# Moving a two-block decoder kernel's modulation pieces out of the second block's mixers and into its feed-forwards, on one core

**Profiler page.** One profiled execution on the slowest core, in us unless ns is written; L12 is line 12 of the kernel. 1 busy time (PEld: TensorE's weight loads), 2 busy tenths in 40 slices (PEclk: granted clock), 3 DMA queues, 4 the chain that ended last, 5 costly groups with the idle time before them and its releaser, 6 DMA issues.

```text
span 2521.2 us, 43390 instructions
## 1 busy us (share of the span) xinstructions
PE 2340.5 (93%) x18326; PEld 2243.6 (89%) x18326; DVE 1737.3 (69%) x2795; ACT 1205.6 (48%) x1858; POOL 368.9 (15%) x362
## 2 busy tenths in 40 slices
PE   1999979998999899999899989999998999898998
PEld 1998979998999899998899978999997999778997
DVE  4775768877676878767776677766877754675444
ACT  2454445545444365454444445434644544455443
POOL 1020030001010210010410114002001300203001
PEclk9999989998999899999899999999999999999999
DMA  7664867675566757764377534775732665332552
GB/s 290 217 216 161 279 223 267 250 267 201 184 211 231 261 216 301 276 231 151 132 286 284 201 118 150 281 283 189 264 137 101 250 218 178 120 104 96 189 186 82
DMA packets 74108, 522.30 MB, mean 207 GB/s; under 512 B 8214, under 2 KB 8250, under 8 KB 12730
## 3 DMA queue, kind: packets, MB, share of 16 engines
q1 hardware_dynamic: 73914, 519.53, 57.2%
HBM read 518.45 MB, written 1.05 MB: 206 GB/s over the span
## 4 chain that ended last, share of the span: by engine, by line
PE 82%; DVE 9%; DMA 3%; ACT 3%; POOL 1%; issue 1%; SPq 0%; POOLq 0%; DVEq 0%; ACTq 0%
PE banks_b L466 16%; PE banks_b L467 16%; PE banks_b L468 16%; PE banks_a L610 5%; PE banks_a L612 5%; PE banks_a L611 5%; PE banks_b L501 2%; PE banks_b L502 2%; PE banks_b L503 2%; DVE w L1800 2%; PE banks_b L484 2%; PE banks_b L485 2%; PE banks_b L490 1%; DMA raw<-in_w_ada 1%; DVE raw L1817 1%
## 5 line engine op out<-in xcount | busy, mean ns | idle before, releaser
L1800 DVE TENSOR_TENSOR w<-raw,w 128x1024 fp32r<-128x1024 f32 (+1 forms) x716 | 835.2, 1208 | 412.5 <-ACT w L1227 412.2
L466 PE MATMUL banks_b<-h,w 128*128 128x256 f32 x3208 | 924.1, 288 | 21.5 <-POOL h L2577 9.4
L467 PE MATMUL banks_b<-h,w 128*128 128x256 f32 x3208 | 913.3, 285 | 0.0
L468 PE MATMUL banks_b<-h,w 128*128 128x256 f32 x3208 | 913.1, 285 | 0.0
L1227 ACT ACTIVATE w<-raw 128x1024 fp32r<-128x1024 f32 (+1 forms) x716 | 693.3, 1017 | 349.5 <-PE banks_a L612 102.1
L466 PEld LDWEIGHTS banks_b<-h,w 128*128 128x128 f32 x3208 | 621.2, 194 | 29.1 <-issue 15.8
L467 PEld LDWEIGHTS banks_b<-h,w 128*128 128x128 f32 x3208 | 621.6, 194 | 3.0 <-issue 2.9
L468 PEld LDWEIGHTS banks_b<-h,w 128*128 128x128 f32 x3208 | 621.3, 194 | 0.0
L1817 DVE CUSTOM_DVE_ANT_0 raw<-raw,c_rows 128x1024 f32<-128x1024 f32 x288 | 376.6, 1344 | 38.2 <-DMA raw<-in_w_ada 21.1
L610 PE MATMUL banks_a<-y,w 128*128 128x256 f32 x1056 | 300.6, 285 | 1.7 <-DVE w L1800 1.7
L612 PE MATMUL banks_a<-y,w 128*128 128x256 f32 x1056 | 299.6, 284 | 0.0
(11 more groups left out here) (370 smaller groups left out, 3289.3 us busy)
## 6 DMA issues: line engine op xcount, KB each, us to landing
raw<-in_ada_w SPq DMA_DIRECT2D x96, 1024.0 KB, 4.9
raw<-in_ffn_in SPq DMA_DIRECT2D x88, 1024.0 KB, 4.9
raw<-in_w_ada SPq DMA_DIRECT2D x48, 1024.0 KB, 5.0
raw<-in_w_up SPq DMA_DIRECT2D x44, 1024.0 KB, 5.0
raw<-in_ffn_out SPq DMA_DIRECT2D x44, 1024.0 KB, 4.9
raw<-in_w_in SPq DMA_DIRECT2D x40, 1024.0 KB, 4.9
raw<-in_w_mg SPq DMA_DIRECT2D x24, 1024.0 KB, 4.9
raw<-in_w_down SPq DMA_DIRECT2D x22, 1024.0 KB, 4.9
```

What stands on the lines that cost most here:

```text
L466: pe.e.matmul(out, w[:, k, 0, c], act[:, k0 + k, 0, :], start=(k == 0), stop=False)
L467: pe.e.matmul(out, w[:, k, 0, c], act[:, k0 + k, 1, :], start=False, stop=False)
L468: m = pe.e.matmul(out, w[:, k, 1, c], act[:, k0 + k, 0, :], start=False, stop=(k == kts - 1))
L1800: dve.e.tensor_tensor(lo, raw, hi.bitcast(F32), ALU.subtract).then_inc(*up("dve_w_lo", t, z))
```

**Old kernel.**

- time, median of 3 runs: 2517.44 us (2515.46 to 2518.27)
- the profiled execution: 2523.0 us, span 2521.2 us, mean granted clock 0.967
- TensorE (PE) busy: 2340.5 us, 93%
- VectorE (DVE) busy: 1737.3 us, 69%
- ScalarE (ACT) busy: 1205.6 us, 48%
- DMA: 522.30 MB, mean 207 GB/s
- modulation passes, L1817: 288, 376.6 us, mean 1344 ns
- rests of weights, L1800: 716, 835.2 us, mean 1208 ns
- chain that ended last: PE 82%, DVE 9%, DMA 3%, ACT 3%

**Task.**

```python
def second_block(x, c, positions, ada_w, ada_b, ...):
    cond = jax.nn.silu(c.astype(F32_2))
    ...
    for i in range(DEPTH_2):          # 4 layers: mLSTM, sliding window, HGRN, differential attention
        mod = jnp.einsum('bd,sde->sbe', cond, ada_w[i]) + ada_b[i][:, None, :]
        shift, scale, gate = jnp.split(mod, 3, axis=-1)
        h = x * (1 + scale[0][:, None]) + shift[0][:, None]
        y = mixer_i(h, ...)
        x = layer_norm(DEEPNORM_ALPHA * x + (1 + gate[0][:, None]) * y, ln_g[i, 0], ln_b[i, 0])
        h = x * (1 + scale[1][:, None]) + shift[1][:, None]
        y = swiglu(h, ffn_w_in[i], ffn_w_out[i])
        x = layer_norm(DEEPNORM_ALPHA * x + (1 + gate[1][:, None]) * y, ln_g[i, 1], ln_b[i, 1])
    return x
```

**Change tried.**

`pace()` now adds a rate of its own to a running count of due pieces, in place of counting calls. In the feed-forwards f = 1 to 5 each call adds 0.6 instead of 0.5. In the four mixers of the second block and in their output projections there is no call any more; only `ahead`, which splits the weights, stays. The hybrid mixers and f = 0 keep 0.5. The `ada_until` calls stay as they are.

```diff
 RAW, PARTS, AHEAD = 3, 3, 2
-ADA_AHEAD, ADA_RATE = 7, 0.5
+ADA_AHEAD, ADA_RATE, ADA_RATE_FFN = 7, 0.5, 0.6
 ARENA = 10760
 HD = P ** -0.5
 MOD = [0, 48, 96, 144, 192, 240]
...
         def vector_program(eng):
             dve = Program(eng)
-            state = {"rounded": 0, "ada": 0, "pieces": 0, "rope": 0}
+            state = {"rounded": 0, "ada": 0, "ada_due": ADA_AHEAD, "rope": 0}
...
-            def pace():
-                state["pieces"] += 1
-                while state["ada"] < len(TODO) and state["ada"] < ADA_AHEAD + ADA_RATE * state["pieces"]:
+            def pace(rate=ADA_RATE):
+                state["ada_due"] += rate
+                while state["ada"] < len(TODO) and state["ada"] < state["ada_due"]:
                     ada_step()
...
-            def piece_begins(*tag):
-                pace()
+            def piece_begins(*tag, rate=ADA_RATE):
+                pace(rate)
                 ahead(*tag)
...
             def out_project(tag, norm):
                 norm.columns()
                 for c in range(4):
-                    if c < 3:
+                    if c < 3 and tag[0] == "wo":
                         pace()
                     ahead(*tag, c)
...
             def ffn(f, l, conv, norm, need):
+
+                rate = ADA_RATE if f == 0 else ADA_RATE_FFN
                 if conv:
                     for i in range(2):
                         dve.e.memset(Ffn.u[i][:, :, 0:2], 0.0).then_inc(*up("dve_step", "conv_edge", f, i))
                 for i in range(N_UP):
                     s = Ffn.s[i % 3]
-                    piece_begins("up", f, i)
+                    piece_begins("up", f, i, rate=rate)
...
-                    piece_begins("gt", f, i)
+                    piece_begins("gt", f, i, rate=rate)
...
                     if 1 <= i < N_UP - 1:
-                        piece_begins("dn", f, i - 1)
+                        piece_begins("dn", f, i - 1, rate=rate)
                     if f == 0 and i in (SETUP_AT, SETUP_AT + 2):
                         (setup if i == SETUP_AT else setup_lam)()
                 ada_until(*need)
...
@@ -2304,14 +2306,14 @@
                 q = Mlstm
                 for kind in ("mq", "mk"):
                     for j in range(2):
-                        piece_begins(kind, j)
+                        ahead(kind, j)
                 ahead("mnar")
...
                 def v_piece(j):
-                    piece_begins("mv", j)
+                    ahead("mv", j)
                     evict_tm(q.v, j, "mv", j)
...
                     if 5 <= i < 9:
-                        piece_begins("mg2", i - 5)
+                        ahead("mg2", i - 5)
                     if 7 <= i < 11:
...
                 def q_piece(j):
-                    piece_begins("sq", j)
+                    ahead("sq", j)
...
                 for j in range(4):
-                    piece_begins("hf", j)
+                    ahead("hf", j)
...
-                piece_begins("hq", 0)
-                piece_begins("hq", 1)
+                ahead("hq", 0)
+                ahead("hq", 1)
                 turned(0)
                 turned(1)
-                piece_begins("hq", 2)
+                ahead("hq", 2)
                 turned(2)
                 turned(3)
-                piece_begins("hq", 3)
+                ahead("hq", 3)
                 for j in range(4):
-                    piece_begins("hg", j)
+                    ahead("hg", j)
                 dve.wait_ge(*landed("in_const3"))
                 for i in range(12):
                     if i < 4:
-                        piece_begins("hv", i)
+                        ahead("hv", i)
...
                 def piece(n, j):
-                    piece_begins(("dq", "dk", "dv")[n], j)
+                    ahead(("dq", "dk", "dv")[n], j)
```

**Forecast.** The prediction took TensorE to bound the kernel where the added work goes. Savings of 2.3 + 2.4 + 4.5, about 9 us, against 1 us for busier feed-forwards, led to 2509.5 us, within 2503 to 2517.

**After the run.** The edit hardly moved the run time (-0.37%).

The kernel after takes 2510.22 us (median of 6 runs, 2508.02 to 2512.86), where the kernel before took 2519.01 us (median of 6 runs beside them). The ratio is 0.9963, interval 0.9953 to 0.9973: 8.8 us, 0.37% faster. The prediction said 2509.5 us within 2503 to 2517.

A forecast was written before the change was run, and what follows sets the result against it.

The forecast's parts named there:

- One pair of passes on mLSTM's chain: In the mLSTM mixer, two VectorE passes ahead of its reciprocals lie on the chain; moving them saves 1.13 + 1.14 us.
- One pair on the window mixer's chain: At the window mixer's head, two VectorE passes ahead of its first weights lie on the chain: 1.23 + 1.14 us.
- HGRN's wait of 5.0 us nearly gone: Among HGRN's gate projections, TensorE's one 5.0 us wait on VectorE's lower weight half nearly goes, saving 4.5 us.
- 1 us lost in the busier feed-forwards: Feed-forwards have room; about 7 us more VectorE work each over 190 us, 28 in the fourth, costs 1 us.
- The pieces: Mixers drop some 7, 4 and 9 modulation pieces; four feed-forwards take about 3, 3, 3 and 11 more, deadlines met.
- The sum: Over the whole kernel, savings of 2.3 + 2.4 + 4.5, about 9 us, against 1 us lost.
- The strongest way to the other side: Delayed weights in the second feed-forward and 3 to 5 us waits outweigh the gain: about 2524 us; slower, chance 0.08.

**Why the prediction was right.**

The predicted time, 2509.5 us, lay 0.7 us from the measured 2510.22, and the mechanism, VectorE's modulation passes that delay TensorE in mixers, was right. Its terms were not: the gains in mLSTM and HGRN were put too small, that in the window mixer too large and the loss in the feed-forwards too small. These errors nearly cancelled, which is luck. The saving forecast was 8 us from a kernel before of 2517.44; measured were 8.8 us, from 2519.01.

**The main cause.** Of the 8.8 us that the change saves, the larger part comes from one modulation piece: the one that stood ahead of the first weight of the HGRN mixer. With that one piece put back into the kernel after (with one each at the heads of the mLSTM and window mixers, which took 154.58 and 109.04 us, 0.0 and 0.5 us more), the ratio to the kernel before rose from 0.9963 to 0.9987 (0.9977 to 0.9996), the time from 2510.2 to 2515.7 us, and the HGRN mixer from 192.59 to 199.05, against 198.95 before. A stage is taken from the first activation of the norm before it to that of the norm behind it, one profile for each kernel. The head of HGRN as VectorE runs it (timeline: start, us, instruction, idle before it), first with the piece, as in that kernel:

```profile
1762.67 1.22 DVE L1817 CUSTOM_DVE_ANT_0 raw<-raw,c_rows 128x1024 f32<-128x1024 f32 x1
1763.82 0.08 DVE L1817 DVE_READ_ACCUMULATOR2_ANT mod<- 128x1 f32 x1
1763.82 1.22 DVE L1817 CUSTOM_DVE_ANT_0 raw<-raw,c_rows 128x1024 f32<-128x1024 f32 x1
1764.96 0.08 DVE L1817 DVE_READ_ACCUMULATOR2_ANT mod<- 128x1 f32 x1
1765.08 0.16 DVE L1821 TENSOR_TENSOR mod<-mod,cols 128x2 f32<-128x2 f32 x1
1765.16 2.35 DVE L1800 TENSOR_TENSOR w<-raw,w 128x1024 fp32r<-128x1024 f32 x2
```

and then without it, in the kernel after:

```profile
1761.72 0.17 DVE L2423 TENSOR_TENSOR small<-cols 128x8 f32<-128x8 f32 x1 [8.64 <-POOL x L2607]
...
1763.82 2.36 DVE L1800 TENSOR_TENSOR w<-raw,w 128x1024 fp32r<-128x1024 f32 x2
1767.22 0.41 DVE L2443 TENSOR_SCALAR t<-t,small 128x256 f32<-128x256 f32 x1 [1.04 <-ACT t L1657]
```

VectorE has just stood idle for 8.64 us until GpSimd finished the norm. TensorE uses up the weights split beforehand, and the next rest (L1800) is what it waits for. From the stage's start, L1800 comes at 17.7 us with the piece and at 15.3 without, and TensorE's wait is 5.0 against 1.9 us. Pieces at later calls cost less: with every piece from mLSTM on moved one call later, at unchanged rates and one piece less in each mixer, HGRN with 9 pieces took 192.87 us, and the whole kernel 2513.2 us (0.9975 of before, 0.9965 to 0.9985). Only about half of what the head piece costs is waiting; the rest goes with the clock.

**The waits and the clock.** Three marks split the HGRN stage, in us from its start: VectorE's first predicated copy (a copy under a mask), the start of its last group of them, and its first addition to x. Behind them stands the mean granted clock of the stage's last 60 us.

| kernel | pieces | first copy | last copy | first addition | clock, last 60 us |
|---|---|---|---|---|---|
| before | 10, first at the head | 97.98 | 158.36 | 174.21 | 0.91 |
| after, with one piece at the head | 1, at the head | 97.99 | 158.45 | 174.29 | 0.91 |
| before, passes in mixers cut to 64 columns | 10, short | 94.50 | 154.89 | 170.72 | 0.91 |
| before, all one call later | 9 | 95.87 | 155.31 | 168.10 | 1.00 |
| after, HGRN's pieces put back | 9 | 95.89 | 155.31 | 168.60 | 0.97 |
| after | 0 | 94.10 | 153.53 | 167.83 | 0.97 |
| before, no pieces in HGRN only | 0 | 94.12 | 153.51 | 166.29 | 1.00 |

Up to the first copy one piece at the head, by itself, costs 3.9 us (97.99 against 94.10), the seven pieces that the kernel before has there cost the same 3.9 (97.98), and seven of which none is at the head 1.8 (95.87). TensorE runs the same 733 matmuls there each time, so its standing and its busy time can be told apart. The windows up to the first copy (us; busy us and instructions of TensorE, its weight loads, VectorE, ScalarE, GpSimd; granted clock, DMA share, GB/s), kernel before, kernel after, and before with all pieces one call later:

```profile
1754.76:1852.74 97.98, 92.14 (x733) 91.11 (x734) 72.04 (x143) 59.52 (x81) 10.18 (x16) 0.97 0.62 226
```

```profile
1748.52:1842.62 94.10, 91.36 (x733) 90.33 (x734) 55.17 (x109) 59.18 (x81) 10.18 (x16) 0.97 0.46 157
```

```profile
1756.23:1852.10 95.87, 90.86 (x733) 89.66 (x734) 71.84 (x143) 59.68 (x81) 10.23 (x16) 0.98 0.63 230
```

TensorE stood for 5.8 us before and 2.7 after: 3.1 us less, which is the wait of 5.0 that fell to 1.9. With the pieces one call later it still stood for 5.0 us, and its waits for weight rests were these:

```profile
PE banks_b L466 <- DVE w L1800: 4.2, 2, 2.6
```

So the later pieces are not free either: they cost 2.3 us of standing, against 3.1 with a piece at the head, but in two waits instead of one. The rest of the change's gain is TensorE's shorter time for the same work, which goes with the clock: 0.8 us up to the first copy (92.14 to 91.36, too little to show in a mean clock of 0.97 in both), and behind it 1 us between the copies and 1.5 to 3 us after them. Between the copies lie 59.4 us and behind them 12.8 to 14.3 at 0.97 or 1.00, but 60.4 to 60.5 and 15.8 to 15.9 at 0.91. So the change's 6.4 us in HGRN are 3.1 us of waiting for VectorE and 3.3 us that go with the clock, 0.8 before the first copy and 2.5 behind it. The HGRN mixer whole, before and after:

```profile
1754.76:1953.71 198.95, 186.41 (x1412) 175.81 (x1412) 153.25 (x403) 102.16 (x148) 22.42 (x30) 0.96 0.44 159
```

```profile
1748.52:1941.11 192.59, 182.70 (x1412) 172.70 (x1412) 128.42 (x353) 101.81 (x147) 20.54 (x30) 0.98 0.33 110
```

With the pieces one call later, of the 6.1 us that this mixer lost, TensorE's busy time with the same 1412 matmuls made 5.7 (186.41 to 180.70, mean clock 0.96 and 0.99) and its standing 0.4: in this profile that gain came almost wholly with the clock. The windows of the last 60 us, kernel before, kernel after, and before with all pieces one call later:

```profile
1893.71:1953.71 60.00, 53.30 (x362) 47.26 (x361) 45.36 (x128) 26.74 (x46) 12.24 (x14) 0.91 0.30 106
```

```profile
1881.11:1941.11 60.00, 52.85 (x377) 47.20 (x376) 41.93 (x129) 27.74 (x46) 10.36 (x14) 0.97 0.21 71
```

```profile
1889.10:1949.10 60.00, 52.84 (x391) 47.18 (x389) 46.66 (x142) 27.80 (x48) 12.24 (x14) 1.00 0.26 88
```

**Point by point.**

- *One pair of passes on mLSTM's chain, 2.3 us.* Right in kind, too small. mLSTM fell by 4.5 us (159.05 to 154.57). Three things add up. Its first long reciprocal started 1.9 us earlier (96.9 us after the stage's start, then 94.9): the foreseen pair of passes. A second pair, which the prediction took for slack, began in the same moment as GpSimd's last split of y, on which the output projection waits. GpSimd's timeline of these splits, before:

```profile
1211.12 1.82 POOL L2577 TENSOR_TENSOR y<-t,y 128x256 fp32r<-128x256 f32 x1 [0.81 <-ACT y L1235]
```

VectorE's of the same time, before:

```profile
1211.14 1.22 DVE L1817 CUSTOM_DVE_ANT_0 raw<-raw,c_rows 128x1024 f32<-128x1024 f32 x1
...
1212.29 1.74 DVE L1817 CUSTOM_DVE_ANT_0 raw<-raw,c_rows 128x1024 f32<-128x1024 f32 x1
```

and GpSimd's after:

```profile
1206.66 0.72 POOL L2579 TENSOR_TENSOR y<-t,y 128x256 fp32r<-128x256 f32 x1 [0.81 <-ACT y L1235]
```

  The split took 1.82 us beside the passes and 0.72 without, 1.1 us more, and the second pass 1.74 instead of 1.22. The remaining 1.5 us lie behind the split and go with the clock, 0.95 from there to the stage's end before and 1.00 after: TensorE ran at half speed from 1214.2 to 1217.4 us, right behind its wait for the split (until 1213.0), and in the kernel after it did not there. TensorE's timelines of the output projection, 2.2 us from the wait's end before:

```profile
1215.24 0.41 PE L468 MATMUL banks_b<-y,w 128*128 128x256 f32 x1
1215.46 0.41 PE L466 MATMUL banks_b<-y,w 128*128 128x256 f32 x1
1215.67 0.41 PE L467 MATMUL banks_b<-y,w 128*128 128x256 f32 x1
```

and 0.7 us from it after (the same spacing goes on there for over 5 us):

```profile
1208.13 0.28 PE L468 MATMUL banks_b<-y,w 128*128 128x256 f32 x1
1208.25 0.28 PE L466 MATMUL banks_b<-y,w 128*128 128x256 f32 x1
1208.37 0.28 PE L467 MATMUL banks_b<-y,w 128*128 128x256 f32 x1
```

  Matmuls start every 0.21 us in the first and every 0.12 us in the second, the lower and the upper of the two levels, 1.2 and 2.4 GHz. The head does not count here, the middle and the end do: mLSTM took 154.58 us with one piece at its head, and 157.94 and 159.93 us with 7 pieces of which none stood there. In these two another pair stood between the first and the second long reciprocal: the second began 105.9 and 106.4 us after the stage's start, against 104.4 before and 102.5 after.
- *One pair on the window mixer's chain, 2.4 us.* Too large: it fell by 1.35 us. Without the passes the rope behind the two weight rests waits for TensorE (it starts 19.3 us after the stage's start, before at 20.3), and TensorE's wait on VectorE's copies at the first scores fell from 5.4 to 4.5 us, so only 0.9 us of them was on the path there.
- *HGRN's wait of 5.0 us nearly gone, 4.5 us.* The step that was mis-sized and misread: the wait fell to 1.9 us, not to nearly nothing, and the stage by 6.4, of which 3.3 came with a clock that the prediction had put at nothing. The prediction laid the wait on three pieces among the gate projections; the first of them, alone at the mixer's head, makes the wait of 5.0 us by itself.
- *1 us lost in the busier feed-forwards.* No run bears out that their work costs time. f = 4 made 18 pieces instead of 7 and took 201.04 against 201.03 us; f = 1 with its convolution took 189.76 against 189.73. With 0.6 in the feed-forwards and all mixer calls kept, f = 2 took 200.77 us, 0.3 us less than before. f = 2 and f = 3 of the kernel after were 1.1 us longer each, by TensorE's own busy time at a clock of 0.98 instead of 0.99; in the kernel with only HGRN changed, f = 2 with its pieces as before took 201.75 us, 0.7 more than the 201.06 of before.
- *The pieces.* The prediction had 7, 4 and 9 pieces leave the three mixers and 88 made by the end of f = 1. The traces have 8, 4 and 10 before, and 4, 3, 4 and 11 more in the feed-forwards from f = 1 on, so 89. Nothing in the sum hung on it.
- *The sum.* Terms of 2.3, 2.4, 4.5 and -1 (8.2 by these terms) stood against 4.5, 1.35, 6.4 and -2.2, which make 10.0 of the 10.8 us between the profiles; stages without any modulation gave the other 0.8. The medians lie 8.8 us apart; the 2 us between them and the profiles are of the size that the clock moves.
- *The strongest way to the other side, waits in the convolution feed-forward.* It did not happen: that stage kept its 189.7 to 189.8 us, with VectorE busy for 160.04 us of them after and 146.55 before.

**The two clock levels and the split of y.** The spacings of 0.21 and 0.12 us are TensorE's two levels, and equal work meets them differently: the differential mixer, with the same instructions before and after, took 157.52 and 155.90 us. The Trainium skill, page "TensorE: Matmul & The Clock Gate", section "What's actually happening", says that TensorE's clock is gated between 1.2 and 2.4 GHz by its recent activity, and that the window of this gate is free-running and does not reset when a kernel starts. The two spacings agree with the two levels; that the gate's window explains the differential mixer is not shown.

The split of y lost 1.1 us beside a pass of 1.22 us. It took 1.82 us again in the kernel with only HGRN changed, whose mLSTM passes stand as before, and 0.73 in both kernels whose pieces stand at other calls. With the passes in mixers cut to 64 columns, 0.22 us each, it took 0.83, and the second short pass 0.74. GpSimd's split and VectorE's passes in that kernel:

```profile
1205.08 0.83 POOL L2580 TENSOR_TENSOR y<-t,y 128x256 fp32r<-128x256 f32 x1 [0.81 <-ACT y L1235]
```

```profile
1205.11 0.22 DVE L1818 CUSTOM_DVE_ANT_0 raw<-raw,c_rows 128x64 f32<-128x64 f32 x1
...
1205.25 0.74 DVE L1818 CUSTOM_DVE_ANT_0 raw<-raw,c_rows 128x64 f32<-128x64 f32 x1
```

So the split lost 1.1 us to a first pass of 1.22 us and 0.1 us to one of 0.22, and the second pass lost 0.5 us both times. The Trainium skill, page "SBUF — State Buffer", section "SBUF: two separate sides", says that VectorE instructions with two SBUF inputs and GpSimd instructions that read SBUF share a pair of ports as an exclusive lock, and that the one that comes second is held for the other's whole instruction. The modulation pass reads two SBUF tensors, raw and c_rows, and the trace agrees with such a hold: the split's loss is the first pass's length less 0.1 us. The two records start only 0.02 us apart and don't tell who came first.

**What stays open.** Why the stretch at half speed at the end of HGRN is long in some kernels; so the half of the HGRN gain that goes with the clock has no shown cause. In the three with TensorE waits on the head's weight rest of 3.0 us or more in one piece (before, after with one piece at the head, before with short passes) the last 60 us had 0.91; in the four others of the table, with single waits of 1.9 or 2.6 us, 0.97 or 1.00. One profile each doesn't make that a rule, and the kernel with the short passes, which cost VectorE little, had 0.91 too. That a lower clock comes with the piece at the head is more than one profile's chance: the mean clock of whole executions was 0.966 to 0.969 in ten with the head pieces put back, 0.968 to 0.971 in six of the kernel after, and 0.968 to 0.972 in ten with all pieces one call later.

**What to carry to other kernels.**

When background work is spread over an in-order engine, first look where single items stand, then how many there are: an item ahead of the first work behind a serial stretch (here a norm) can fall on the chain whole. It did so in one of three such places: one piece cost 6.5 us at the head of HGRN, 0.5 at that of the window mixer and nothing at that of mLSTM, whose chain had its costly places in the middle and at the end. So each head is tried by itself. Here one shift by a single call, with the rates kept and one piece less in each mixer, gave 0.25%, where the whole change gave 0.37%. An experiment that changes a rate also changes every place behind it, so a gain from it says nothing of the rate until the places are held.

**What the runs showed of the hardware.**

VectorE passes over two SBUF tensors and GpSimd's split of y lengthened one another when they met. Beside passes of 1.22 us the split's 0.72 us became 1.82 and the second pass's 1.22 became 1.74; beside passes of 0.22 us the split took 0.83 and the second pass 0.74.

TensorE's clock moved about as much time as the waits themselves: in HGRN 3.1 us less waiting came with 3.3 us of clock, in mLSTM 3.0 with 1.5, and where the pieces stood one call later 0.4 us less standing came with 5.7 us less busy time for the same matmuls. The clock also took back up to 1.1 us in stages that ran the same matmuls (f = 2 at 0.99 and 0.98). So with changes of about 10 us in 2500, a single stage's length is read with its granted clock beside it, and 1 to 1.6 us of a stage in one profile is nobody's gain.
